# Moving the exponential ahead of two other ScalarE jobs in a pipelined attention step, and one more wait on TensorE

**Profile.** The page is one execution under the profiler, slowest core; times in us unless marked ns, Lnnn a source line. Parts: engine busy times, 40 slices in busy tenths (PEclk is TensorE's granted clock), DMA queues, the critical chain, the costliest instruction groups (busy, mean ns, idle before and its releaser), DMA issues. The chain is left out here.

```text
span 1681.1 us, 21456 instructions
## 1 busy us (share of the span) xinstructions
PE 1599.9 (95%) x7536; PEld 955.3 (57%) x7536; DVE 548.1 (33%) x1698; ACT 596.1 (35%) x1601; POOL 518.3 (31%) x490
## 2 busy tenths in 40 slices
PE   6898899999999999989999997999999999999998
PEld 5555455555555555544444495657657657667443
DVE  3352445343222222211222301134334444345122
ACT  4131344543333333321112121245546545456100
POOL 0012344353423322310000200237546556556000
PEclk9999899999999999999999998999999999999999
DMA  8412100100411110042110811310010010100321
GB/s 254 116 54 47 22 11 13 23 1 1 113 26 26 26 26 26 1 137 76 50 50 25 231 38 38 76 26 14 1 39 14 2 39 14 26 14 2 132 81 63
DMA packets 110434, 82.97 MB, mean 49 GB/s; under 512 B 51392, under 2 KB 99648, under 8 KB 109920
## 3 DMA queue, kind: packets, MB, share of 16 engines
q1 hardware_dynamic: 107776, 71.82, 15.5%
q0 software_dynamic: 2384, 9.08, 1.8%
q10 hardware_dynamic: 144, 0.49, 0.1%
HBM read 68.27 MB, written 11.01 MB: 47 GB/s over the span
## 5 line engine op out<-in xcount | busy, mean ns | idle before, releaser
L691 PE MATMUL PS<-hT,w_slots 128*128 128x512 f32 x864 | 428.7, 599 | 2.8 <-PEq L349 1.5
L929 POOL TENSOR_SCALAR work_odd<-work_odd 128x64 f32<-128x64 f32 (+8 forms) x224 | 264.8, 1195 | 204.3 <-DVE work_odd L996 176.0
L929 POOL TENSOR_SCALAR work<-work 128x256 f32<-128x256 f32 (+7 forms) x160 | 199.7, 1249 | 353.3 <-DVE work L993 353.3
L691 PEld LDWEIGHTS PS<-hT,w_slots 128*128 128x128 f32 x864 | 149.4, 192 | 68.5 <-issue 62.3
L975 DVE CUSTOM_DVE_ANT_0 PS<-PS,work_odd 128x64 f32<-128x64 f32 (+4 forms) x192 | 105.3, 559 | 233.9 <-PE PS L834 201.1
L890 ACT ACTIVATE work<-PS 128x256 f32<-128x256 f32 (+3 forms) x192 | 80.1, 432 | 253.8 <-PE PS L862 253.5
L890 ACT ACTIVATE work_odd<-PS 128x384 f32<-128x384 f32 (+3 forms) x228 | 99.7, 462 | 196.3 <-PE PS L862 196.0
L1077 PE MATMUL PS<-work,oT 128*128 128x512 f32 x384 | 166.0, 592 | 0.7 <-PEq L761 0.7
L834 PE MATMUL PS<-keys,queries 128*128 128x512 f32 (+4 forms) x512 | 134.3, 385 | 1.0 <-ACT work_odd L899 1.0
L899 ACT ACTIVATE work_odd<-PS,work_odd 128x64 f32<-128x64 f32 (+8 forms) x224 | 123.5, 557 | 11.9 <-DVE work_odd L975 11.6
L1077 PEld LDWEIGHTS PS<-work,oT 128*128 128x128 f32 x384 | 72.4, 190 | 89.4 <-issue 89.4
(11 more groups left out here) (232 smaller groups left out, 2004.7 us busy)
## 6 DMA issues: line engine op xcount, KB each, us to landing
w_slots<-w_mem_kv SPq DMA_DIRECT2D x16, 512.0 KB, 4.3
w_slots<-w_in_odd SPq DMA_DIRECT2D x13, 512.0 KB, 3.9
work<-x SPq DMA_DIRECT2D x8, 512.0 KB, 8.9
w_slots<-w_in_even SPq DMA_DIRECT2D x8, 512.0 KB, 4.1
w_slots<-w_in_even SPq DMA_DIRECT2D x16, 256.0 KB, 3.8
work<-w_out_even SPq DMA_DIRECT2D x8, 512.0 KB, 6.2
work_odd<-x SPq DMA_DIRECT2D x8, 512.0 KB, 4.6
x_scratch<-work_odd SPq DMA_DIRECT2D x8, 512.0 KB, 2.9
```

The lines of the kernel that those rows point to most:

```text
L691: return nc.tensor.matmul(PS[:, bank, :], w[:, m, :], hT[:, m, cut], start=m == 0, stop=m == KT - 1)
L929: ins = nc.gpsimd.tensor_scalar(cut, cut, coef[:, p["col"]:p["col"] + 1], None, ALU.mult)
```

**Old kernel.**

- time, median of 3 runs: 1683.52 us (1683.26 to 1683.62)
- the profiled execution: time, span: 1683.26 us, 1681.1 us
- mean granted TensorE clock: 0.985
- PE busy: 1599.9 us (95%)
- ScalarE (ACT) busy: 596.1 us (35%)
- VectorE (DVE) busy: 548.1 us (33%)
- GpSimd (POOL) busy: 518.3 us (31%)

**Task.**

```python
def masked_softmax(logits, mask, sink=None):
    logits = jnp.where(mask, logits, NEG_INF)
    m = jnp.max(logits, axis=-1, keepdims=True)
    ...
    p = jnp.where(mask, jnp.exp(logits - m), 0.0)
    denom = jnp.sum(p, axis=-1, keepdims=True)
    ...
    return p / jnp.maximum(denom, 1e-30)

def reference(...):
    for l in range(DEPTH):
        h = rms_norm(x, norm_pre[l])
        mem_n = rms_norm(mem, mem_norm[l])
        # even: concat(mla * silu(g), swa * silu(g), mem * silu(g)) @ w_out
        # odd:  concat(nsa * silu(g), mem * silu(g)) @ w_out
        y = even_layer(...) if l % 2 == 0 else odd_layer(...)
        x = x + rms_norm(y, norm_post[l])
    return x
```

**Patch.** In a step of the attention pipeline, ScalarE's exponential of unit s comes right behind the first evacuation, ahead of the second evacuation and of the copies of the transposed tiles; before, it came last. Besides, TensorE's reuse of a PSUM bank that a gate job filled waits also for VectorE's combining of the gate; before, it waited for ScalarE alone. No operation is added or removed but these semaphore waits.

```diff
@@ TensorE, reuse of a bank: in product() and ahead of a unit's scores @@
                                 pe.wait_ge(fill_act, act_n[n, 0])
-                                if (n, 0) in dve_n and not jobs[n].get("gate"):
+                                if (n, 0) in dve_n:
                                     pe.wait_ge(fill_dve, dve_n[n, 0])
@@ ScalarE @@
                 for s in range(-1, steps):
                     evacuate(2 * s)
-                    evacuate(2 * s + 1)
-                    if 0 <= s - look < NU:
-                        for grp in units[s - look]["groups"]:
-                            act.wait_ge(tr_done, grp["g"] + 1)
-                            if grp["old"] is not None:
-                                act.wait_ge(pv_done, grp["old"] + 1)
-                            w = len(grp["tiles"]) * P
-                            nc.scalar.activation(pt_sb[:, grp["cell"] * P:grp["cell"] * P + w], PS[:, TP[grp["g"] % 2], 0:w],
-                                                 ACT.Copy).then_inc(ev_done, 1)
                     if 0 <= s < NU:
                         u = units[s]
                         act.wait_ge(max_done, s + 1)
...
                         ins.then_inc(exp_done, 1)
+                    evacuate(2 * s + 1)
+                    if 0 <= s - look < NU:
+                        for grp in units[s - look]["groups"]:
+                            act.wait_ge(tr_done, grp["g"] + 1)
+                            if grp["old"] is not None:
+                                act.wait_ge(pv_done, grp["old"] + 1)
+                            w = len(grp["tiles"]) * P
+                            nc.scalar.activation(pt_sb[:, grp["cell"] * P:grp["cell"] * P + w], PS[:, TP[grp["g"] % 2], 0:w],
+                                                 ACT.Copy).then_inc(ev_done, 1)
```

**Predicted.** TensorE was taken to bound the kernel; waits of 48, perhaps 15 and some 5 us, counted at about three quarters for overlap, gave 50 us (earlier GpSimd feeding: 2 us at most), so 1733 us, range 1696 to 1772.

**After the run.** Slower: a run takes 2.6% more time than it did.

The changed kernel took 1726.60 us (1723.22 to 1729.64) against 1683.41 us before: the ratio is 1.0256, with a 95% interval of 1.0235 to 1.0276, so it is slower by 43.2 us. The profiled execution has a span of 1725.4 us, 44.3 us more than before, at a mean granted TensorE clock of 0.980 instead of 0.985.

The account below looks back on a forecast made before the run.

Parts of the forecast that it names:

- The place it was read from: One PV burst in NSA, step at 1257 us: with the exponential first, a new TensorE wait of about 1.6 us.
- The NSA term: 16 NSA groups with upper-half queries: waits at PV burst and transposes, 16 x 3 = 48 us before the three-quarters count.
- the even layer's: Even layer together with NSA's lighter half: shorter exponentials, perhaps 15 us more before the three-quarters count.
- the two terms: NSA upper-half groups: one wait of about 1.6 us at the PV burst, about as much again at the transposes.
- The gate wait: TensorE's added wait on VectorE's combining before reusing a gate's bank: some 5 us.
- The oversized first term: Waits at PV burst and transposes in 16 NSA groups with upper-half queries: 48 us before the three-quarters count.
- The other side: In most steps an early minimum lets the exponential fit ScalarE's idle time; 11.4 us of waits shrink, about 1675 us; chance 0.07.

**Why the prediction was right, and which of its terms were not.**

The prediction was 1733 us, slower by 50; measured were 1726.6, slower by 43.2.

**The main cause is ScalarE's order.** With the order changed alone the kernel took 1713.4 us, 30 us more than before. The prediction had reasoned that an exponential which needs VectorE's minimum of its own step would hold back the evacuation of a fill job's bank and the copies of transposed tiles behind it, and that TensorE would wait for them. That is what happened: ScalarE's wait for the minimum ahead of an exponential went from 31.1 us in the two largest entries to 421.7 in the three largest, and TensorE's wait for copied tiles ahead of PV bursts from 18.1 (11.4 + 6.7) to 39.2 us (23.5 + 15.7). One exponential stands between the copies of two steps in either order; it is not longer, it is another one. Before it was that of the step before, whose minimum was ready long since; now it is that of the same step. The Trainium skill, "Perfetto Trace Analysis", Tensor Engine Instruction, calls the queues of ScalarE and VectorE strict FIFO; the trace agrees, with ScalarE idle for 1.26 us ahead of an exponential and the evacuation and the copy starting in order behind it.

**The place it was read from was read rightly.** The prediction took one NSA burst and added the minimum's end, the exponential, the evacuation and the copy to a new wait of about 1.6 us. At that burst the changed kernel waits 1.45 us.

**The NSA term was too large and the even layer's too small.** The prediction counted two such waits of 1.5 us in each of 16 groups, one at the PV burst and one at the transposes, three quarters of it real: 36 us for NSA's query blocks of the upper half and 11 for the rest of NSA and the even layer. With the order changed alone, NSA lost 20.8 us and MLA 12.2 (paired matmuls of the two traces), and SWA with memory attention gained 1.4. The number of waits was the error, above all of those at the transposes. In NSA the waits for copies at PV bursts went from 15 to 21 and from 11.4 to 23.5 us, those at the transposes from 1 to 5 and from 0.5 to 3.3 us: 14.9 us more, where the two terms came to 18 each. MLA alone lost more than the 11 us counted for it, the rest of the even layer and NSA's lighter blocks together. Four of its bursts, at 266, 285, 327 and 346 us of the kernel before, began there only 0.4 to 1.0 us behind the last transposes, and each lost 0.9 to 1.6 us; in the stretch from 600 to 700 us, where TensorE is full, the bursts began 2.0 to 2.9 us behind them and nothing was lost.

**The gate wait was three times too cheap.** The prediction gave some 5 us to TensorE's added wait for VectorE's combining of a gate. Alone it cost 14.8 (1698.1 us). The bank was free in truth when ScalarE had read it, and the combining reads SBUF only; but VectorE does it behind the next unit's minimum, so TensorE waited 2.44 us at one place where it had waited 0.16, and 9.1 us in all. With the gate combined ahead of that minimum, and the wait kept, the kernel took 1690.6 us: half of the cost gone. The oversized first term and this undersized one cancelled in the sum; that it came closer than its parts is luck.

**The clock was left out of the sum.** The mean granted clock fell from 0.985 to 0.980. (1 - 0.980) x 1725.4 - (1 - 0.985) x 1681.1 = 34.5 - 25.2 is about 9 us. Together with 21.1 us more of waiting at PV bursts, 9.7 for the combining and some 4 at the transposes (4.8 instead of 1.1) that is 44 of the 44.3 us between the profiled spans. The close match is partly luck: the clocks are rounded to 0.001, which is 1.7 us; TensorE's idle time in all grew by 32.2 us (113.4 instead of 81.2), some 2 less than these waits; and its busy time grew by 12.1, some 3 more than the clock explains, which was not taken apart. By the same reckoning the stage of the even layer's output product, which the change doesn't touch, took 1.7 us more: its first matmuls started 0.85 instead of 0.43 us apart, as those at half clock do. The Trainium skill, "TensorE: Matmul & The Clock Gate", Part 1: The HAM clock gate, says that the gate follows how busy TensorE has lately been, and names two states, 1.2 and 2.4 GHz. The traces agree on the two states: after a wait of 2.44 us a stretch of 3 us had 0.50, and with the wait cut to 0.96 us the same matmuls ran at 1.00. But the length of the last wait alone does not decide it: at one PV burst of NSA TensorE waited 2.84 us both in the changed kernel and with the order changed alone, and a stretch of 3 us soon after the wait had 1.00 in the first and 0.50 in the second.

**The other side did not come.** The prediction's way to a faster kernel was that the minimum would be ready well before the transposes, so that the exponential fitted into ScalarE's idle time. The idle time was there, 449.5 us of it ahead of the copies, but the minimum wasn't: ScalarE now spends that time ahead of the exponential. Nor was there much to gain by scaling sooner: TensorE waited for GpSimd for 1.3 us before and for 0.8 after.

What stays open: how the 30 us divide between copies and second evacuation. Moving the copies alone behind the exponential took 1706.2 us (22.9 more), moving the evacuation alone to the end 1701.5 (18.2 more); both have a wait of their own on TensorE, and they overlap when made together.

**What to carry to other kernels.**

In an in-order queue, ask of each operation when its input is ready, not how long it runs: an exponential that waits for this step's minimum belongs behind the work whose input is there already, even on an engine that is busy 35% of the time. Here the wrong order cost 30 us. A wait for an engine that only tidies up behind the real reader of a buffer is paid with everything that stands in that engine's queue ahead of it; here a combining of 0.67 us cost 2.44 us at one place and 14.8 us in all. When new waits are put on the engine that sets the kernel's time, allow for the clock that it can lose behind them.

**What the runs showed of the hardware.**

Waits of 2 to 3 us on a TensorE that was otherwise nearly full often had a stretch at 1.2 GHz behind them, but not always. In the changed kernel it came behind a wait of 2.44 us at a gate's bank in both places where there was one; behind a wait of 2.84 us at a PV burst it did not, and with the order changed alone it came behind the same wait of 2.84 us. It can come without a long wait too: in the changed kernel the first matmuls of the even layer's output product started 0.85 us apart, behind waits of 1.16, 0.47, 0.47 and 0.72 us. So such a loss can be foreseen only roughly.

In the changed kernel the loss through the clock, about 9 us, was as large as all its waits for VectorE's combining, 9.7 us, and part of it, 1.7 us, fell into a stage that the change does not touch.
